# Expert weights in one 2 MB transfer per slot, gate and up in alternate slots

**Trace summary.** The page is one execution under the profiler, slowest core; times in us unless marked ns, Lnnn a source line. Parts: engine busy times, 40 slices in busy tenths (PEclk is TensorE's granted clock), DMA queues, the critical chain, the costliest instruction groups (busy, mean ns, idle before and its releaser), DMA issues.

```text
span 1898.7 us, 26588 instructions
## 1 busy us (share of the span) xinstructions
PE 1767.5 (93%) x9905; PEld 1063.5 (56%) x9905; DVE 766.4 (40%) x1450; ACT 411.5 (22%) x613; POOL 251.5 (13%) x128
## 2 busy tenths in 40 slices
PE   4599899999999999899799999999999999999995
PEld 0178788887899999799433333333333333333331
DVE  1021676676434533543643333333333333333333
ACT  1001111111333333333122222222211222112221
POOL 1000000000555445466000000000000000000000
PEclk7788999999999999899899999999999999999997
DMA  9945779784766775998799999999999999999994
GB/s 398 412 147 153 224 252 297 228 278 153 250 216 202 242 252 188 282 307 288 267 376 423 425 422 425 425 423 425 423 425 424 424 426 422 425 424 424 426 421 186
DMA packets 231537, 627.95 MB, mean 331 GB/s; under 512 B 10684, under 2 KB 186836, under 8 KB 187604
## 3 DMA queue, kind: packets, MB, share of 16 engines
q1 hardware_dynamic: 229552, 621.97, 85.7%
q10 hardware_dynamic: 1956, 5.60, 0.8%
HBM read 622.82 MB, written 2.10 MB: 329 GB/s over the span
## 4 chain that ended last, share of the span: by engine, by line
PE 60%; DMA 32%; DVE 6%; issue 1%; SPq 1%; ACT 0%; DVEq 0%; ACTq 0%
DMA weight_slots<-in_w_e_up 25%; PE bank_A L1190 12%; PE bank_A L819 11%; PE bank_L L1005 6%; DMA weight_slots<-in_w_ada 6%; PE bank_T L1161 5%; PE bank_A L1021 3%; PE bank_A L1022 3%; PE bank_A L1020 3%; PE bank_L L1124 3%; DVE ada_acc L1276 2%; PE bank_OM L1051 1%; PE bank_OM L1148 1%; PE bank_A L1062 1%; PE bank_T L1062 1%
## 5 line engine op out<-in xcount | busy, mean ns | idle before, releaser
L1190 PE MATMUL bank_A<-weight_slots,region_m 128*64 128x512 f32 x2048 | 456.4, 595 | 19.1 <-DMA weight_slots<-in_w_e_up 17.6
L1190 PEld LDWEIGHTS bank_A<-weight_slots,region_m 128*64 128x64 f32 x2048 | 142.3, 137 | 310.7 <-issue 273.9
L819 PE MATMUL bank_A<-region_a,weight_slots 128*128 128x256 f32 (+1 forms) x1344 | 287.0, 375 | 2.3 <-DVE region_a L1304 2.2
L819 PEld LDWEIGHTS bank_A<-region_a,weight_slots 128*128 128x128 f32 x1344 | 252.0, 194 | 34.6 <-issue 6.6
L1161 PE MATMUL bank_T<-weight_slots,region_m 128*64 128x512 f32 x1024 | 234.0, 599 | 1.9 <-DVE region_m L1721 1.9
L1693 DVE TENSOR_TENSOR x_resid<-x_resid,bank_OM 128x512 f32<-128x512 f32 x130 | 83.5, 684 | 291.3 <-PE bank_OM L1148 291.3
L1276 DVE SCALAR_TENSOR_TENSOR ada_acc<-weight_slots,c_T,ada_acc 128x256 f32<-128x256 f32 x360 | 188.8, 524 | 12.9
L494 POOL TENSOR_TENSOR weights_low<-weight_slots,weights_high 128x1024 fp32r<-128x1024 f32 x64 | 157.7, 2475 | 198.6 <-ACT weights_high L650 196.9
L1020 PE MATMUL bank_A<-h_high,weights_high 128*128 128x256 f32 x512 | 147.8, 289 | 0.0
L1161 PEld LDWEIGHTS bank_T<-weight_slots,region_m 128*64 128x64 f32 x1024 | 71.0, 137 | 136.0 <-issue 134.0
L1021 PE MATMUL bank_A<-h_low,weights_high 128*128 128x256 f32 x512 | 144.8, 283 | 0.0
(11 more groups left out here) (314 smaller groups left out, 1881.3 us busy)
## 6 DMA issues: line engine op xcount, KB each, us to landing
weight_slots<-in_w_e_gate SPq DMA_DIRECT2D x128, 1024.0 KB, 21.1
weight_slots<-in_w_e_up SPq DMA_DIRECT2D x128, 1024.0 KB, 23.1
weight_slots<-in_w_e_down SPq DMA_DIRECT2D x64, 2048.0 KB, 22.1
weight_slots<-in_w_ada SPq DMA_DIRECT2D x48, 2048.0 KB, 9.9
weight_slots<-in_w_in SPq DMA_DIRECT2D x38, 2048.0 KB, 13.7
weight_slots<-in_w_o SPq DMA_DIRECT2D x8, 2048.0 KB, 10.7
weight_slots<-in_w_a_up SPq DMA_DIRECT2D x16, 512.0 KB, 4.1
weight_slots<-in_w_b_out SPq DMA_DIRECT2D x8, 1024.0 KB, 8.3
```

Source lines behind the costliest of these rows:

```text
L819: last = mm(bank[name][:, t0:S], w[:, k, j * P:(j + 1) * P], hT[:, k, t0:], start=(k == 0), stop=(k == KC - 1))
L1190: last = mm(A0[g * TILE:(g + 1) * TILE, :], hsel[:, ks % HC, ks // HC, :], w[:, g, k, :], start=(ks == 0), stop=(ks == KC - 1), skip_group ...
```

**Timings so far.**

| what | value |
|---|---|
| time, median of 3 (lowest to highest) | 1897.27 us (1896.58 to 1899.31) |
| the profiled execution: its own time | 1900.58 us |
| the profiled execution: its span | 1898.7 us |
| TensorE (PE) busy | 1767.5 us, 93% of the span |
| share of DMA in the chain that ended last | 32%, of it 25% transfers of `in_w_e_up` |
| read from device memory | 622.82 MB |
| gate transfers, up transfers | 128 each, 1024 KB, 21.1 us and 23.1 us from issue to landing |
| down transfers | 64, 2048 KB, 22.1 us from issue to landing |
| gate and up matmuls (L1190) | 2048 records, 456.4 us busy, 19.1 us idle before them, of it 17.6 us for `in_w_e_up` |

**Reference program.**

```python
def chunk(args):
    tc, cc = args                                  # 128 tokens, their weight per expert
    a = jnp.einsum('nd,edf->nef', tc, w_gate)      # w_gate: 32 x 2048 x 512
    u = jnp.einsum('nd,edf->nef', tc, w_up)        # w_up:   32 x 2048 x 512
    act = jax.nn.silu(a) * u * cc[:, :, None]
    return jnp.einsum('nef,efd->nd', act, w_down)  # w_down: 32 x 512 x 2048
```

**Change tried.** Slots w0 and w2 now hold eight chunks of gate, w1 and w3 eight chunks of up. Before, each of the four held four chunks of gate and four of up. Each slot is one transfer of 2 MB, in which a partition has one contiguous piece of 16 KB; it was two transfers of 1 MB with pieces of 8 KB. TensorE waits for both slots of a half ahead of its first matmul. The order of the matmuls is as before; the slot of gate is given back after the last gate matmul of the half, the slot of up after the last up matmul, one matmul later. `HC` is 8 and `QC` is 4.

```diff
-DMAS = {("gate", "w2"): 3, ("expert", "w0"): 2, ("expert", "w1"): 2, ("expert", "w2"): 2, ("expert", "w3"): 2}
+DMAS = {("gate", "w2"): 3}
...
             def load_in(n, e, t):
                 claim(f"w{n}", "expert", t)
-                v = W[:, n, :].rearrange("p (g k f) -> p g k f", g=2, k=QC)
-                for g, src in ((0, gate_v), (1, up_v)):
-                    sp.dma_start(v[:, g], src[e][:, n * QC:(n + 1) * QC, :]).then_inc(slot_in[f"w{n}"], 16)
+                v = W[:, n, :].rearrange("p (k f) -> p k f", k=HC)
+                sp.dma_start(v, (gate_v, up_v)[n % 2][e][:, n // 2 * HC:(n // 2 + 1) * HC, :])\
+                    .then_inc(slot_in[f"w{n}"], 16)
...
                 pe.wait_ge(hsel_ready, t + 1)
                 pe.wait_ge(gus_ready, t + 1)
-                for n in range(4):
-                    slot(n, "expert", t)
-                    w = W[:, n, :].rearrange("p (g k f) -> p g k f", g=2, k=QC)
-                    for k in range(QC):
-                        ks = n * QC + k
+                for half in range(2):
+                    n = 2 * half
+                    for g in range(2):
+                        slot(n + g, "expert", t)
+                    w = W[:, n:n + 2, :].rearrange("p g (k f) -> p g k f", k=HC)
+                    for k in range(HC):
+                        ks = half * HC + k
                         for g in range(2):
                             last = mm(A0[g * TILE:(g + 1) * TILE, :], hsel[:, ks % HC, ks // HC, :], w[:, g, k, :],
                                       start=(ks == 0), stop=(ks == KC - 1), skip_group_check=True)
-                    last.then_inc(slot_free[f"w{n}"], 1)
-                    if n == 1 and not over:
+                            if k == HC - 1:
+                                last.then_inc(slot_free[f"w{n + g}"], 1)
+                    if half == 0 and not over:
```

**After the run.** Change in run time: -0.41%.

| | before | after |
|---|---|---|
| median of 6 executions each (lowest to highest) | 1897.88 us (1896.58 to 1899.31) | 1890.84 us (1889.69 to 1891.78) |
| span of the profiled execution | 1898.7 us | 1888.3 us |
| one expert in the steady part of the stream | 29.68 us | 29.37 us |

The ratio is 0.9959, with a 95% interval from 0.9949 to 0.997: 7.0 us faster (5.7 to 9.7 us).

A forecast was written before the change was run, and what follows sets the result against it. The prediction took the weight stream to bound the expert stage: 1897.3 us + 3.4 for the later TensorE start - 2 for the stream's possible gain = 1898.7 us, range 1890 to 1904 us.

The forecast's parts named there:

- the bound: Expert stage: the weight stream bounds the kernel, 29.7 us per expert at 424 GB/s; TensorE waits once per expert, 0.89 us.
- the stream's gain: Expert weight stream: halved gate and up pieces and fewer transfers most likely gain nothing; -2 us was let stand.
- this very case: Expert weight stream: if down's windows hide a rate of 429 GB/s, an expert takes 29.3 us; 30 give back 11 us.
- the three windows of the prediction: One expert: down's 16 KB pieces, then two windows of 8 KB pieces, engines full, at 422, 420 and 429 GB/s.
- the later start on TensorE: Second half of an expert starts when both slots have landed: hidden within the stream, +3.4 us after the last expert's landing.
- the slots that come free later: Slots 0 and 2 come free up to 3.6 us later; costs nothing where the stream restarts, as expert 2 waits for the plan.

**Why the prediction was wrong.**

**The main cause of the outcome.** The kernel became 7.0 us faster because its expert weights come in longer contiguous pieces (a piece is one contiguous run of one partition: of gate and up 8 KB before, 16 KB after). The stream of weights sets the end, its DMA engines are full, and each piece costs an engine 9.4 to 9.7 ns beyond its bytes. Halving the number of gate and up pieces took an expert from 29.68 to 29.37 us. With 8 KB pieces put back into the changed kernel, and all else on the stream's side left, the period (the time from one expert to the next) was 29.675 us and the kernel took 1903.55 us, not 1890.84 us (9.3 of these 12.7 us are the 0.31 us per expert, over 30 experts); with 4 KB pieces the period was 30.27 us. The number of transfers has no part in it: 6 and 10 transfers per expert, both with 8 KB pieces, gave 29.675 and 29.678 us. What in the chip holds a piece up, its descriptor or the read of device memory, no run here tells apart.

**What was right: the bound.** The prediction said that the weight stream bounds the kernel in this stage, with TensorE waiting once per expert. The changed kernel and the runs made beside it show the DMA engines full, and every one became slower or faster with its stream, or with what stands behind the last landing.

**The step that failed: the stream's gain.** The forecast was 1898.7 us, 1.4 us slower than before; it came out 7.0 us faster, at the low end of the range of 1890 to 1904 us. The prediction read the rate of 16 KB pieces off a window of 10 us over down's transfers, 422 GB/s, found it no better than the 420 and 429 GB/s of the 8 KB windows, took it as most likely that "the stream's rate is fixed by the engines and nothing is gained", and let 2 us stand. The runs showed 0.313 us per expert, which over 30 experts is 9.4 us; between the restart of the stream and the last landing the traces have 8.9 us. The prediction had this very case as its bound (29.3 us per expert, 11 us in all) and gave it a fifth. The reading failed because these windows of 10 us can't carry a difference of 1.6%. The windows were the thirds of one expert, begun as a slot landed. Cut 2 us earlier, the same expert of the kernel before reads otherwise, with down, which was in the middle, now the fastest:

```profile
1737.40:1747.20 9.80, 8.90 (x46) 3.21 (x44) 2.81 (x5) 2.26 (x3) 0.00 (x0) 1.00 1.02 434
1747.20:1757.10 9.90, 9.90 (x52) 3.86 (x50) 1.83 (x3) 1.50 (x3) 0.00 (x0) 1.00 1.00 417
1757.10:1767.10 10.00, 10.00 (x50) 3.45 (x48) 5.54 (x10) 2.34 (x2) 0.00 (x0) 1.00 1.02 424
```

Two windows of 8 KB pieces differ by 7 GB/s here, as much as the effect that was sought. The rate of a window counts each piece whole where it starts, and 16 engines that each carry a piece of 16 KB over an edge hold 0.26 MB, 6% of what such a window moves. The first window was not of down alone either: 64 of its 287 pieces are of 8 KB. Worked out from the packets of the same trace, each counted by the share of its time that lies in the window, the three windows of the prediction read 428, 422 and 422 GB/s, and those cut 2 us earlier 428, 423 and 422. So the trace of the kernel before held the difference, and the reading lost it. With 9.7 ns per piece the difference is plain: an 8 KB piece takes an engine 301 + 9.7 ns and a 16 KB piece 602 + 9.7 ns (the bytes at 27.2 GB/s per engine, from (29.365 us - 48 x 9.7 ns) for 786 KB per engine), which is 422 and 428.5 GB/s, and 424 for the mix of the kernel before.

The Trainium skill, "DMA: Bandwidth & Descriptors", under "Where 436 GB/s comes from", gives 435.2 GB/s as the ceiling of all 16 ports; 16 x 27.2 GB/s, the rate left here when the cost of the pieces is taken away, is 435 GB/s and agrees. In the same page of the Trainium skill, "Why small descriptors are slow (HBM only)" names about 3 cycles of overhead per packet. At the 850 MHz that the Trainium skill gives for the fabric this would be 3.5 ns (an estimate from that page of the Trainium skill); the measured cost per piece is nearly three times that, and the measurement decides.

**What was right: the later start on TensorE.** The prediction took 3.4 us for the second half's later start, paid once behind the last landing and hidden within the stream. With that wait put alone into the kernel before, the period stayed 29.675 us and the kernel took 3.4 us more (interval 1.5 to 5.1 us). In the pair of traces before and after, only 2.1 us show up between the last landing of up and the end. The 7.09 us of matmuls in place of 3.65 us are there. But in the kernel before, TensorE had idled 1.85 us just ahead of its last down matmuls, and its granted clock was 0.57 as they began, near the lower of its two levels, 1.2 of 2.4 GHz; in the kernel after it was 1.00 at the same place. First before, then after:

```profile
1864.90:1866.40 1.50, 0.00 (x0) 0.00 (x0) 1.50 (x4) 0.15 (x1) 0.00 (x0) 1.00 0.92 393
1866.40:1870.10 3.70, 3.62 (x10) 1.18 (x12) 0.03 (x1) 0.00 (x0) 0.00 (x0) 0.57 0.14 58
```

```profile
1854.00:1857.40 3.40, 1.62 (x12) 0.93 (x12) 2.79 (x5) 0.93 (x2) 0.00 (x0) 1.00 0.07 29
1857.40:1861.00 3.60, 3.53 (x16) 1.06 (x16) 0.02 (x1) 0.00 (x0) 0.00 (x0) 1.00 0.00 0
```

The same 16 matmuls took 5.35 us before and 3.65 us after, 1.7 us, which leaves 3.4 - 1.7 = 1.7 of the 2.1 us; the other 0.4 us are open. With 8 KB pieces in the changed kernel the fall came elsewhere, after an idle time of 2.40 us for the last landing, and stretched the last half's matmuls from 7.09 to 8.78 us:

```profile
1856.40:1858.80 2.40, 0.06 (x2) 0.00 (x0) 2.18 (x4) 0.00 (x0) 0.00 (x0) 1.00 1.04 440
1858.80:1863.20 4.40, 4.34 (x14) 1.63 (x16) 0.00 (x0) 0.00 (x0) 0.00 (x0) 0.61 1.01 432
```

That is 1.7 us of the 3.5 us by which that run exceeded the 1900 us expected of it. With the wait alone put into the kernel before it was the same, and the 16 matmuls of down behind it ran at their full 3.65 us:

```profile
1856.12 8.78 PE L1192 MATMUL bank_A<-weight_slots,region_m 128*64 128x512 f32 x32 [2.59 <-DMA weight_slots<-in_w_e_up]
```

So that trace and the one before pay 1.7 us for the clock once each, in different places, and differ by the wait; the trace after pays nothing for it there. Whether each execution of a kernel has the fall at the same place was not tested; the profiles are one execution each.

**What was right: the slots that come free later.** The prediction held that the plan, which names the expert to load, and not a slot sets the start of expert 2's stream. In the trace after, the plan is written at 970.24 us and slots w0 and w1 are issued at 971.62 and 972.15 us, with the same 1.4 us between plan and issue as before (973.83 and 975.22 us), and the stream reads 418 GB/s and more from 976 us on. No loss shows there.

The sum by what the runs showed is 1897.9 - 9.4 + 3.4 = 1891.9 us, beside 1890.8 us measured. The 1.1 us left over is less than the uncertainty of the gain (5.7 to 9.7 us); the 1.7 us of clock that the trace after does not pay would more than cover it, but that rests on one execution of each kernel.

**What to carry to other kernels.**

Where the DMA engines are full and the stream sets the end, count pieces, not transfers: bytes per engine over the bare rate plus about 10 ns per piece fits the period at 4, 8 and 16 KB. Merge transfers only where that makes contiguous pieces longer, and keep all 128 partitions in each. A difference of 1 to 2% in a rate is read from windows of hundreds of us or from a period over many repeats, not from a window of 10 us that counts each piece whole where it starts; and what a coarser wait adds is priced at the end of the stream, where nothing hides it.

**What the runs showed of the hardware that was not expected.**

- A transfer over 64 or 32 of the 128 partitions streams at half rate: 213 GB/s beside 421 GB/s for transfers over 128 partitions in the same run, with all engines shown as full, and a second such transfer for the other partitions right behind it doesn't fill the gap. It made the kernel 32% slower.
- Each contiguous piece cost 9.4 to 9.7 ns of engine time beyond its bytes, from 4 to 16 KB, and 10 or 6 transfers per expert make no difference of 0.01 us in 29.68 us.
- Near the end an idle time of TensorE of 1.85 us in the kernel before, of 2.40 us with 8 KB pieces in the changed kernel and of 2.59 us with the wait alone put into the kernel before was followed by a granted clock of about 0.6 over the next 4 us, at 1.7 us for the kernel. In the changed kernel, and behind the earlier fall in those two runs, the same 1.85 us was not followed by one. That the idle time is the cause is argued, not tested.
